# Another order for GpSimd's sums and gate weights, and another spread of the modulation's pieces, in a two-layer hybrid diffusion backbone

## The chip, the cores and the metric

The kernel runs on one core of a Trainium2 chip, as one program. The metric is the device time of one execution in microseconds (us). Before the change it is 4155.64 us, the median of three runs (4154.57 to 4156.17).

## The reference, cut to what matters

All arithmetic is in float32. There are two layers. Each runs 512 latent tokens and 256 context tokens of width 1024; the last layer needs the context only as far as the scan, so from its branches on it works on 512 columns, while layer 0 works on 768.

```
for l in range(2):
    sh1, sc1, g1, sh2, sc2, g2 = split(silu(c) @ w_mod[l] + b_mod[l], 6)     # the modulation
    h  = rms_norm(x) * (1 + sc1) + sh1
    z  = h @ w_in[l]                                # one projection, split among the branches and gates
    a  = rwkv(z)                                    # A: bidirectional delta-rule scan
    b  = silu(layer_norm(depthwise_conv(u * sigmoid(v)))) @ conv_out       # B: u, v columns of z
    s  = (u2 * (w_s @ layer_norm(v2) + b_s)) @ sgu_out                     # C: u2, v2 = gelu(columns of z)
    g  = sigmoid(gate columns of z)                 # three gates of 1024
    x += g1 * ((a @ rwkv_out * g[0] + b * g[1] + s * g[2]) @ w_merge)
    x += g2 * swiglu(rms_norm(x) * (1 + sc2) + sh2)
out = rms_norm(x)
```

`layer_norm` takes a mean and a mean of squares over 512 channels. The modulation is a matrix product of one vector with a 1024 x 6144 matrix, once for each layer and stream.

## The kernel before, in words

The kernel writes its own order for every engine and its own semaphores; nothing is scheduled for it. Activations lie with channels on the 128 partitions and tokens along the free axis, in one large tile named `arena`.

Weights come as one stream of chunks of 512 KB (`w_stream`), in the order in which TensorE uses them, into a ring of four slots. SyncE loads chunk n into slot n mod 4 (`load_chunk`, L743) as soon as chunk n - 4 is free (`loads`, L788), strictly in stream order. A chunk is free when the last matmul that reads it is done.

The change is in the branch phase, which follows the scan in both layers. Its order on TensorE is the list that `whole_flow` (L246) writes; the stream's order of chunks (`flow_chunks`), the order of marks on GpSimd (`names_branch`, list `g`) and the loops of the engines are all read from that list. Its entries are:

- `cb`, `ca` (conv gate and value), `su`, `sv` (the spatial unit's u and v): one tile of 128 output channels each. `project` (L692, its matmul is L697) runs eight matmuls of 128x512 and, in layer 0, eight more of 128x256 over the same chunk, so a tile's chunk is free when the tile ends.
- `m1.0`, `m1.1`, ...: one piece of the modulation, which has its own chunk and two short matmuls (L846). Layer 0 has 48 pieces in its flow, layer 1 has 32. `t1`, `t2`, ... turn a finished third (L858).
- `G00`, `G10`, ...: a pair of gate tiles as seven half-size products of sums (L1389, in the order 1, 6, 5, 7, 2, 3, 4). `Gbi` is branch b, pair i. GpSimd forms the four sums of weight halves that products 5, 6, 7 and 3 need (`gate_weights`, lines 2747 to 2759) from the two chunks, and VectorE combines the results (L2539). The first chunk of a pair is free after product 2, the fifth of seven, the second after product 4, the last.
- `smean`, `svar`, `cmean`, `cvar`: means over channels for the two layer norms, as a matmul with ones (also L697). Their inputs are sums over four channel tiles on GpSimd (`summed`, L2729): `sa` (values of `sv`), `sq` (their squares), `ya` (conv outputs), `yq` (their squares).
- `tr`, `sp` (L1419, L1428): the spatial unit's transposes and products.
- `p0x`, `p2x`, `p1x`: output projections of the branches A, C and B for channel tile x (also L697). VectorE multiplies each by its gate (`part`, L2534). For B and C it writes into one of two buffers in turn, so the third such part waits until GpSimd has added the first (`merge_add`, L2780) to the merged sum. `p02` takes the PSUM tile that VectorE's part of `p10` frees.

GpSimd works through one list: `sa`, weights of `G00`, `sq`, weights of `G10`, `ya`, weights of `G20`, weights of `G01`, `yq`, and then for each entry of the flow from `G01` on either the weights of a pair two ahead or the additions. ScalarE reloads the scan's output from DRAM in parts at the ends of `su3` and of the `sv` tiles, and loads the spatial unit's parameters after `cb3`, on its own DMA queue.

Of the kernel before, what the change touches and what calls it, by code (L numbers as in the profile page):

```python
# [109 lines left out]
CU, VTK, M0 = (12, 13, 15, 18), (14, 16, 17, 19), (55, 52, 53, 54, 14, 16, 17, 19)  # L110
# [135 lines left out]
def whole_flow(l):  # L246


    out = []
    mods = iter([f"m{m}.{q}" for m in mod_thirds(l) for q in range(MOD_ITEMS)])  # L250

    def entry(name, n=0):
        out.extend([name] + list(itertools.islice(mods, n)))

    for name in ("cb2", "ca2", "cb3", "su3", "ca3", "sv0", "sv1", "sv2", "sv3"):
        entry(name, 2)
    entry("smean")
    out.append(f"t{mod_thirds(l)[0]}")
    out.extend(itertools.islice(mods, 2))
    entry("G00")  # L260
    entry("svar", 6)
    for j in range(CT):
        entry(f"tr{j}")
    for j in range(CT):
        entry(f"sp{j}")
    entry("p00", 2)
    entry("G10", 4)
    entry("p01")
    out.append(f"t{mod_thirds(l)[1]}")
    for name in ("cmean", "G20", "cvar", "G01", "p20", "p21", "p10", "p11"):  # L270
        entry(name)
    for i in range(1, KT // 2):
        a, b = 2 * i, 2 * i + 1
        if i > 1:
            entry(f"G0{i}", 2)
        else:
            out.extend(itertools.islice(mods, 2))
        entry(f"p0{a}", 1)
        entry(f"G1{i}", 2)
        entry(f"p0{b}", 1)  # L280
        entry(f"G2{i}", 2)
        for name in (f"p2{a}", f"p2{b}", f"p1{a}", f"p1{b}"):
            entry(name)
        if l == 0 and i == 2:
            out.append("t3")
    assert next(mods, None) is None
    return out
# [7 lines left out]
def merge_flow(l):  # L295
    flow = whole_flow(l)
    return flow[flow.index("p00"):]
# [32 lines left out]
def names_branch(l):  # L330
    a = list(GELU_EARLY) + ["cb2", "cb3", "su3"] + [f"sv{j}" for j in range(CT)]
    a += [f"ssq{j}" for j in range(CT)] + ["G00c", "sln", "sr"] + [f"sn{j}" for j in range(CT)] + [f"tr{j}" for j in range(CT)]
    a += ["G00l", "G00h", "G00r"] + [f"G10{x}" for x in "clhr"] + [f"csq{j}" for j in range(CT)] + [f"G20{x}" for x in "clhr"]
    a += ["cln", "cr", "G01c"] + [f"cs{j}" for j in range(CT)] + [f"G01{x}" for x in "lhr"]
    a += [f"{n}{x}" for n in pairs_of_gates(l)[4:] for x in "clhr"]
    v, early = [], LAST_TURN_TAPS[l][1]
    for j in range(CT):
        v += [f"u{j}"] if j >= 2 else []
        for n in range(len(conv_taps(l))):
            if (j, n) == ((1, early) if early < len(conv_taps(l)) else (2, 0)):  # L340
                at = len(v) - (j == 2)
                v[at:at] = ["h1", "h2", "h3", "h4"]
            v += [f"y{j}_{n}"] + [x for x in SIDE[l].get((j, n), []) if x[:3] != "mod"]
    v += [f"{x}{j}" for j in range(CT) for x in ("sp", "uv")]
    v += ["p00"] + [f"G10{x}" for x in COMBINED] + ["p01"] + [f"cc{j}" for j in range(CT)] + [f"G20{x}" for x in COMBINED]
    v += [f"G01{x}" for x in COMBINED[:4]] + [f"cn{j}" for j in range(CT)] + [f"G01{x}" for x in COMBINED[4:]]
    for n in whole_flow(l)[whole_flow(l).index("G01") + 1:]:
        v += [f"{n}{x}" for x in COMBINED] if n[0] == "G" else [n] if n[0] == "p" else []
    gates = [[f"{n}w{k}" for k in (1, 2, 3, 4)] for n in pairs_of_gates(l)]
    g = SUMS[:3] + gates[0] + SUMS[3:6] + gates[1] + SUMS[6:9] + gates[2] + gates[3] + SUMS[9:]  # L350
    after = iter(gates[4:])
    for n in merge_flow(l)[merge_flow(l).index("G01"):]:
        if n[0] == "G":
            g += next(after, [])
        elif n[:2] in ("p1", "p2"):
            g += [n.replace("p", "m")]
    pe = list(GELU_EARLY)
    for n in whole_flow(l):
        pe += [f"{n}.{k}" for k in GATE_PRODUCTS] if n[0] == "G" else [n] if n[0] != "t" or n[1] == "r" else []
    return dict(PE=pe, A=a, V=v, G=g)  # L360
# [38 lines left out]
def build(nc, x_in, c_in, w_stream, ups_in, par_in, const_in, scanmask_in, sgu_w_in, sgu_b_in, out):  # L399
# [3 lines left out]
    with ExitStack() as st:  # L403
# [2303 lines left out]
        def _(pool):  # L2707
# [8 lines left out]
            def branch_phase(l):  # L2716
# [48 lines left out]
                gate_weights("G10")  # L2765
                summed("ya", lambda j: V.at(f"y{j}_{len(conv_taps(l)) - 1}"), NT, [CY + j for j in range(CT)])
                gate_weights("G20")
                gate_weights("G01")
                summed("yq", lambda j: A.at(f"csq{j}"), CU[0], CU)
                before = {}  # L2770

                def merge_add(name):
# [9 lines left out]
                added = [x for x in parts_of_merge() if x[1] != "0"]  # L2782
                flow = merge_flow(l)
                upcoming = iter(pairs[4:])
                for name in flow[flow.index("G01"):]:
                    if name[0] == "G":
                        following = next(upcoming, None)
                        if following:
                            gate_weights(following)
                    elif name in added:  # L2790
                        merge_add(name)

            def ffn_phase(l):

# [184 lines left out]
```

## Time and profile before

| | |
|---|---|
| time, median of 3 runs | 4155.64 us (4154.57 to 4156.17) |
| the profiled execution's own time | 4153.69 us |
| its span, first to last instruction | 4151.6 us |
| mean granted TensorE clock | 0.983 of full speed |
| TensorE busy with matmuls | 3931.3 us (95%) |
| VectorE, ScalarE, GpSimd busy | 39%, 27%, 10% |
| DMA | 294.16 MB, mean 71 GB/s |
| weight chunks, issued by SyncE | 472 of 512 KB, median 3.7 us from issue to landing |

All times are those of one profiled execution. A row of the timeline gives the start in us from the span's beginning, the duration, engine, line, operation and shapes, how many equal instructions it merges, and in brackets how long the engine sat idle before it and what ended that. A float32 matmul appears as two records, so a tile of 16 matmuls reads x32. The branch phase lies at about 1043 to 1640 us in layer 0 and 3267 to 3663 us in layer 1.

### The profile page before, as it was taken

The page shows a single profiled execution, that of the slowest core. Times are in us where ns is not written, and L with a number is a line of the kernel's source. Part 1 is how long each engine was busy: PE and PEld are TensorE (multiplying, and loading weights), DVE is VectorE, ACT ScalarE, POOL GpSimd, SP SyncE. Part 2 cuts the span into 40 slices and gives each one's busy share as a digit, 9 for nine tenths or more (in the row PEclk, how much of TensorE's full clock was granted, in tenths as well). Part 3 has the DMA queues.
Part 4 walks back from the last instruction along what each step waited for, and adds up shares of the span by engine and source line. Part 5 has one row for each costly group of instructions (what it writes and reads, how often), then busy time and mean ns, then how long its engine had stood idle before and what let it go on. Part 6 is the DMA issues. An engine that isn't in the chain of part 4 may idle for free.

```text
span 4151.6 us, 111541 instructions
## 1 busy us (share of the span) xinstructions
PE 3931.3 (95%) x51440; PEld 2573.0 (62%) x51440; DVE 1622.4 (39%) x2677; ACT 1141.2 (27%) x2005; POOL 426.1 (10%) x340
## 2 busy tenths in 40 slices
PE   7999999999987999999999989999998988999999
PEld 3566666666544555655545656666665445678887
DVE  3656666654941111322210255655554411132211
ACT  3444444442021000200000244544443211020100
POOL 0000000000022221122200000000000022314410
PEclk9999999999999999999999999999999999999999
DMA  5000000000431323211123400000010342242245
GB/s 201 25 8 24 24 24 24 29 27 26 160 121 47 95 82 93 82 55 61 61 76 102 145 25 9 23 23 23 23 33 28 129 168 63 84 142 90 90 132 155
DMA packets 80943, 294.16 MB, mean 71 GB/s; under 512 B 9184, under 2 KB 13536, under 8 KB 80096
## 3 DMA queue, kind: packets, MB, share of 16 engines
q1 hardware_dynamic: 72576, 252.74, 19.3%
q10 hardware_dynamic: 6624, 29.04, 1.8%
q8 instruction: 408, 6.68, 0.7%
q0 software_dynamic: 1280, 5.24, 0.3%
q14 instruction: 55, 0.45, 0.0%
HBM read 273.36 MB, written 13.63 MB: 69 GB/s over the span
## 4 chain that ended last, share of the span: by engine, by line
PE 89%; ACT 4%; issue 2%; DVE 2%; DMA 2%; POOL 1%; ACTq 0%; SPq 0%; DVEq 0%; POOLq 0%
PE psum L1078 16%; PE psum L1525 15%; PE psum L1481 12%; PE psum L962 11%; PE psum L697 11%; PE psum L1389 9%; PE psum L974 5%; PE psum L1110 2%; PE psum L688 2%; PE psum L922 2%; DMA ring<-w_stream_in 2%; PE psum L940 1%; PE psum L846 1%; ACT arena L1888 1%; ACT L1556 0%
## 5 line engine op out<-in xcount | busy, mean ns | idle before, releaser
L1078 PEld LDWEIGHTS psum<-arena 32*32 32x32 f32 (+3 forms) x40512 | 695.5, 117 | 357.7 <-issue 282.7
L1078 PE MATMUL psum<-arena 32*32 32x32 f32 (+4 forms) x40512 | 787.2, 207 | 87.2 <-issue 54.6
L962 PE MATMUL psum<-arena,ring 128*128 128x512 f32 (+1 forms) x1408 | 572.4, 523 | 5.4 <-issue 2.9
L1481 PE MATMUL psum<-arena,ring 128*128 128x256 f32 (+1 forms) x1920 | 518.1, 432 | 0.0
L697 PE MATMUL psum<-arena,ring 128*128 128x512 f32 (+1 forms) x1264 | 472.9, 532 | 33.5 <-DVE arena L2534 24.1
L1481 PEld LDWEIGHTS psum<-arena,ring 128*128 128x128 f32 x1920 | 364.8, 190 | 153.5 <-issue 116.2
L697 PEld LDWEIGHTS psum<-arena,ring 128*128 128x128 f32 x1264 | 241.9, 193 | 265.3 <-issue 208.0
L1525 PE MATMUL psum<-arena 128*128 128x384 f32 (+1 forms) x1344 | 368.6, 432 | 0.0
L962 PEld LDWEIGHTS psum<-arena,ring 128*128 128x128 f32 x1408 | 239.3, 190 | 145.1 <-issue 118.7
L1525 PEld LDWEIGHTS psum<-arena 128*128 128x128 f32 x1344 | 255.4, 190 | 106.4
L1525 PE MATMUL psum<-arena,ring 128*128 128x384 f32 (+1 forms) x1008 | 278.5, 432 | 0.0
L1525 PEld LDWEIGHTS psum<-arena,ring 128*128 128x128 f32 x1008 | 191.5, 190 | 79.6
L2713 POOL DMA_DIRECT2D ya_spill<-arena x16 | 8.8, 550 | 2215.4 <-DVE arena L2368 2215.4
L2651 DVE TENSOR_TENSOR arena<-psum,arena 128x384 f32<-128x384 f32 (+1 forms) x210 | 99.2, 489 | 315.6 <-PE psum L1525 315.6
L1389 PE MATMUL psum<-arena 128*128 128x384 f32 (+1 forms) x768 | 216.4, 435 | 1.0 <-POOL arena L2750 0.9
L2633 DVE SCALAR_TENSOR_TENSOR arena<-psum,mod,arena 128x256 f32<-128x256 f32 x80 | 37.2, 482 | 433.6 <-PE psum L1481 433.6
L1389 PEld LDWEIGHTS psum<-arena 128*128 128x128 f32 x768 | 147.4, 192 | 63.5 <-issue 2.8
L1389 PE MATMUL psum<-arena,ring 128*128 128x384 f32 (+1 forms) x576 | 173.2, 445 | 12.1 <-DMA ring<-w_stream_in 9.0
L1556 ACT ACT_TABLE_LOAD x102 | 130.9, 1283 | 185.5 <-PE psum L974 85.5
L2192 DVE TENSOR_TENSOR arena<-arena 128x768 f32<-128x768 f32 x192 | 175.1, 931 | 11.3 <-ACT arena L1785 6.4
L2175 DVE SCALAR_TENSOR_TENSOR arena<-arena,par 128x255 f32<-128x255 f32 (+18 forms) x296 | 166.1, 595 | 5.4
L2539 DVE TENSOR_TENSOR arena<-psum,arena 128x384 f32<-128x384 f32 (+1 forms) x120 | 56.7, 489 | 268.3 <-PE psum L1389 268.2
(153 smaller groups left out, 3760.7 us busy)
## 6 DMA issues: line engine op xcount, KB each, us to landing
ring<-w_stream_in SPq DMA_DIRECT2D x472, 512.0 KB, 3.7
x_spill<-arena ACTq DMA_DIRECT2D x2, 3072.0 KB, 8.7
arena<-x_spill ACTq DMA_DIRECT2D x16, 384.0 KB, 6.6
arena<-ya_spill ACTq DMA_DIRECT2D x6, 768.0 KB, 6.1
ring<-w_stream_in ACTq DMA_DIRECT2D x8, 512.0 KB, 6.3
arena<-x_in ACTq DMA_DIRECT2D x1, 3072.0 KB, 14.1
arena<-ups_in SPq DMA_DIRECT2D x16, 192.0 KB, 2.4
ya_spill<-arena POOLq DMA_DIRECT2D x8, 384.0 KB, 7.1
```

Source lines behind the costliest of these rows:

```text
L688: last[x] = eng.matmul(psum[:, tiles[x], a - c0:b - c0], lhsT=lhs[x][k], rhs=rhs[k][:, a:b], start=(k == 0), stop=(k == KT - 1), skip_grou ...
L697: mm = eng.matmul(psum[0:lhs[k].shape[-1], tile, a - off:b - off], lhsT=lhs[k], rhs=rhs[k][:, a:b], start=(k == 0), stop=(k == len(lhs) - ...
L962: mm = pe.matmul(bank(j, z=b - a), lhsT=w[k], rhs=hs[k][:, a:b], start=(k == 0), stop=(k == KT - 1))
L974: pe.matmul(bank(b, z=z - a), lhsT=lhs, rhs=rhs[:, a:z], start=True, stop=True).then_inc(ev.sem, 2 if skip else 1)
L1078: return pe.matmul(out, lhsT=lhs, rhs=rhs, start=start, stop=stop, skip_group_check=True)
L1389: mm = pe.matmul(bank(FREE_BANK[i], z=m), lhsT=left[:, k * P:k * P + P], rhs=right[:, k], start=(k == 0 and i != 2), stop=(k == 3), skip_g ...
L1481: mm = pe.matmul(psum[:, tile, a - c0:b - c0], lhsT=w, rhs=mov[k][:, a:b], start=(k == 0), stop=(k == len(mov) - 1), skip_group_check=True)
L1525: mm = pe.matmul(bank(b, z=m), lhsT=left[:, k * P:k * P + P], rhs=right[:, k], start=(k == 0 and i != 2), stop=(k == 3), skip_group_check= ...
L1556: act.add_instruction(mybir.InstLoadActFuncSet(name=nc.get_next_instruction_name(), engine=act.engine, act_func_set_id=n))
L2175: return dve.scalar_tensor_tensor(out=out, in0=in0, scalar=w, in1=out, op0=ALU.mult, op1=ALU.add)
L2192: dve.tensor_tensor(out, a, b, ALU.mult).then_inc(ev.sem, 1)
L2651: dve.tensor_tensor(out, x, y, op).then_inc(*V.mark(name))
```

## The change

Two tables of order change, and nothing is computed otherwise.

In `whole_flow`, each of the first eight tiles (`cb2` to `sv2`) is followed by three pieces of the modulation instead of two (`sv3` keeps two). The two pieces between `t1` and `G00` go, `svar` is followed by two instead of six, and `G10` by two instead of four. The counts up to `p01` are the same, 32.

On GpSimd, `yq` comes ahead of the weights of `G01`, and the weights of `G11` come behind the additions of `p20`, `p21`, `p10` and `p11` instead of ahead of them. Later weights keep their places.

```diff
     for name in ("cb2", "ca2", "cb3", "su3", "ca3", "sv0", "sv1", "sv2", "sv3"):
-        entry(name, 2)
+        entry(name, 2 if name == "sv3" else 3)
     entry("smean")
     out.append(f"t{mod_thirds(l)[0]}")
-    out.extend(itertools.islice(mods, 2))
     entry("G00")
-    entry("svar", 6)
+    entry("svar", 2)
...
     entry("p00", 2)
-    entry("G10", 4)
+    entry("G10", 2)
     entry("p01")
...
-    g = SUMS[:3] + gates[0] + SUMS[3:6] + gates[1] + SUMS[6:9] + gates[2] + gates[3] + SUMS[9:]
+    g = SUMS[:3] + gates[0] + SUMS[3:6] + gates[1] + SUMS[6:9] + gates[2] + SUMS[9:] + gates[3]
     after = iter(gates[4:])
-    for n in merge_flow(l)[merge_flow(l).index("G01"):]:
-        if n[0] == "G":
+    for n in merge_flow(l)[merge_flow(l).index("G01") + 1:]:
+        if n[:2] in ("p1", "p2"):
+            g += [n.replace("p", "m")]
+        if n[0] == "G" or n == "p11":
             g += next(after, [])
-        elif n[:2] in ("p1", "p2"):
-            g += [n.replace("p", "m")]
...
                 gate_weights("G20")
+                summed("yq", lambda j: A.at(f"csq{j}"), CU[0], CU)
                 gate_weights("G01")
-                summed("yq", lambda j: A.at(f"csq{j}"), CU[0], CU)
...
-                for name in flow[flow.index("G01"):]:
-                    if name[0] == "G":
+                for name in flow[flow.index("G01") + 1:]:
+                    if name in added:
+                        merge_add(name)
+                    if name[0] == "G" or name == "p11":
                         following = next(upcoming, None)
                         if following:
                             gate_weights(following)
-                    elif name in added:
-                        merge_add(name)
```

The file after the change is one line shorter from L267 on, so L846 reads L845 there, L697 reads L696 and so on.

How instructions stand now is shown at three places of layer 0. The first is TensorE at the first tiles; the rows run from the end of the pieces behind `cb2` to the start of `cb3` (before) and from `ca2` to the start of `cb3` (after). `weights_in_n` is the semaphore of ring slot n. Before:

```order
L846 MATMUL psum<-ring,arena 32x512
L697 MATMUL psum<-arena,ring 128x512 [waits weights_in_2]
L697 MATMUL psum<-arena,ring 128x512 x7
L697 MATMUL psum<-arena,ring 128x256 x8
L846 MATMUL psum<-ring,arena 32x512 [waits weights_in_3]
L846 MATMUL psum<-ring,arena 32x512
L846 MATMUL psum<-ring,arena 32x512 [waits weights_in_0]
L846 MATMUL psum<-ring,arena 32x512
L697 MATMUL psum<-arena,ring 128x512 [waits weights_in_1,branch0_A]
```

After:

```order
L696 MATMUL psum<-arena,ring 128x512 [waits weights_in_3]
L696 MATMUL psum<-arena,ring 128x512 x7
L696 MATMUL psum<-arena,ring 128x256 x8
L845 MATMUL psum<-ring,arena 32x512 [waits weights_in_0]
L845 MATMUL psum<-ring,arena 32x512
L845 MATMUL psum<-ring,arena 32x512 [waits weights_in_1]
L845 MATMUL psum<-ring,arena 32x512
L845 MATMUL psum<-ring,arena 32x512 [waits weights_in_2]
L845 MATMUL psum<-ring,arena 32x512
L696 MATMUL psum<-arena,ring 128x512 [waits weights_in_3,branch0_A]
```

Before, one tile is in slot 2 and the next in slot 1; after, both are in slot 3, and so are all nine tiles from `cb2` to `sv3`.

The second place is TensorE behind the last products of `G10`, up to the start of `p01`. Before:

```order
L1389 MATMUL psum<-arena,ring 128x384 x3
L846 MATMUL psum<-ring,arena 32x512 [waits weights_in_1]
L846 MATMUL psum<-ring,arena 32x512
L846 MATMUL psum<-ring,arena 32x512 [waits weights_in_2]
L846 MATMUL psum<-ring,arena 32x512
L846 MATMUL psum<-ring,arena 32x512 [waits weights_in_3]
L846 MATMUL psum<-ring,arena 32x512
L846 MATMUL psum<-ring,arena 32x512 [waits weights_in_0]
L846 MATMUL psum<-ring,arena 32x512
L697 MATMUL psum<-arena,ring 128x512 [waits weights_in_1,branch0_V]
```

After:

```order
L1388 MATMUL psum<-arena,ring 128x384 x3
L845 MATMUL psum<-ring,arena 32x512 [waits weights_in_3]
L845 MATMUL psum<-ring,arena 32x512
L845 MATMUL psum<-ring,arena 32x512 [waits weights_in_0]
L845 MATMUL psum<-ring,arena 32x512
L696 MATMUL psum<-arena,ring 128x512 [waits weights_in_1,branch0_V]
```

Before, `p01` shares its slot with the first of the four pieces; after, with the first chunk of `G10`, which is free after the fifth of its seven products.

The third place is GpSimd from the weights of `G01` to the first additions; 2747 to 2759 are the weights, 2729 is `yq`, 2780 the additions. Before:

```order
L2747 TENSOR_TENSOR arena<-ring 128x512 [waits branch0_PE,weights_in_0,weights_in_1]
L2750 TENSOR_TENSOR arena<-arena,ring 128x512 [waits branch0_G]
L2754 TENSOR_TENSOR arena<-ring 128x512 [waits branch0_PE]
L2759 TENSOR_TENSOR arena<-ring,arena 128x512 [waits branch0_G,branch0_PE]
L2729 TENSOR_TENSOR arena<-arena 128x768 [waits branch0_A]
L2729 TENSOR_TENSOR arena<-arena 128x768 [waits branch0_G,branch0_A] x2
L2747 TENSOR_TENSOR arena<-ring 128x512 [waits branch0_PE,weights_in_0,weights_in_1]
L2750 TENSOR_TENSOR arena<-arena,ring 128x512 [waits branch0_G]
L2754 TENSOR_TENSOR arena<-ring 128x512 [waits branch0_PE]
L2759 TENSOR_TENSOR arena<-ring,arena 128x512 [waits branch0_G,branch0_PE]
L2780 TENSOR_TENSOR arena<-arena 128x768 [waits branch0_V] x2
L2780 TENSOR_TENSOR arena<-arena 128x768 [waits branch0_V,branch0_G] x2
```

After:

```order
L2728 TENSOR_TENSOR arena<-arena 128x768 [waits branch0_A]
L2728 TENSOR_TENSOR arena<-arena 128x768 [waits branch0_G,branch0_A] x2
L2746 TENSOR_TENSOR arena<-ring 128x512 [waits branch0_PE,weights_in_0,weights_in_1]
L2749 TENSOR_TENSOR arena<-arena,ring 128x512 [waits branch0_G]
L2753 TENSOR_TENSOR arena<-ring 128x512 [waits branch0_PE]
L2758 TENSOR_TENSOR arena<-ring,arena 128x512 [waits branch0_G,branch0_PE]
L2779 TENSOR_TENSOR arena<-arena 128x768 [waits branch0_V] x2
L2779 TENSOR_TENSOR arena<-arena 128x768 [waits branch0_V,branch0_G] x2
L2746 TENSOR_TENSOR arena<-ring 128x512 [waits branch0_PE,weights_in_0,weights_in_1]
L2749 TENSOR_TENSOR arena<-arena,ring 128x512 [waits branch0_G]
L2753 TENSOR_TENSOR arena<-ring 128x512 [waits branch0_PE]
L2758 TENSOR_TENSOR arena<-ring,arena 128x512 [waits branch0_G,branch0_PE]
```

`yq` now stands ahead of four operations that wait for TensorE and for two chunks, and the four additions stand ahead of the next four.

## Rows read from the trace of the kernel before

**Rows 1.** The chain that ended last, by engine (the page's part 4).

```profile
PE 89%; ACT 4%; issue 2%; DVE 2%; DMA 2%; POOL 1%; ACTq 0%; SPq 0%; DVEq 0%; POOLq 0%
```

**Rows 2.** Timeline of TensorE, columns as above: first tiles of both layers.

```profile
1076.88 1.07 PE L846 MATMUL psum<-ring,arena 128*32 128x512 f32 x8
1077.88 10.59 PE L697 MATMUL psum<-arena,ring 128*128 128x512 f32 x32
...
3275.29 7.13 PE L697 MATMUL psum<-arena,ring 128*128 128x512 f32 x16
```

**Rows 3.** Timeline of TensorE around `G10`, layer 0, then layer 1.

```profile
1205.15 1.06 PE L846 MATMUL psum<-ring,arena 128*32 128x512 f32 x8
1208.85 4.17 PE L1389 MATMUL psum<-arena,ring 128*128 128x384 f32 x8 [2.63 <-DMA ring<-w_stream_in]
...
3392.67 1.97 PE L1389 MATMUL psum<-arena,ring 128*128 128x256 f32 x8 [2.64 <-DMA ring<-w_stream_in]
```

**Rows 4.** DMA issues (KB, us to landing) at ends of `cb2`, `cb3`, `sv0`, `sv2`.

```profile
ring<-w_stream_in SPq DMA_DIRECT2D x1, 512.0 KB, 3.6
...
ring<-w_stream_in SPq DMA_DIRECT2D x1, 512.0 KB, 5.7
...
ring<-w_stream_in SPq DMA_DIRECT2D x1, 512.0 KB, 4.9
...
ring<-w_stream_in SPq DMA_DIRECT2D x1, 512.0 KB, 5.6
```

**Rows 5.** Timeline of TensorE from the end of `G10` to `p01`, both layers.

```profile
1228.77 1.91 PE L846 MATMUL psum<-ring,arena 128*32 128x512 f32 x12
...
1235.73 13.12 PE L697 MATMUL psum<-arena,ring 128*128 128x512 f32 x32 [2.13 <-DMA ring<-w_stream_in]
...
3406.06 1.91 PE L846 MATMUL psum<-ring,arena 128*32 128x512 f32 x12
...
3412.77 10.00 PE L697 MATMUL psum<-arena,ring 128*128 128x512 f32 x16 [1.80 <-DMA ring<-w_stream_in]
```

**Rows 6.** Timeline of TensorE: `cvar`, both layers, and layer 1's first product of `G01`.

```profile
1274.73 2.62 PE L697 MATMUL psum<-arena,const 128*128 128x512 f32 x4 [4.91 <-POOL arena L2729]
...
3441.47 1.10 PE L697 MATMUL psum<-arena,const 128*128 128x512 f32 x2 [4.14 <-POOL arena L2729]
3442.40 3.53 PE L1389 MATMUL psum<-arena,ring 128*128 128x256 f32 x8
```

**Rows 7.** Timeline of GpSimd, layer 0: `yq`, first weight of `G11`, additions.

```profile
1268.64 1.81 POOL L2729 TENSOR_TENSOR arena<-arena 128x768 f32<-128x768 f32 x1
...
1325.89 1.26 POOL L2747 TENSOR_TENSOR arena<-ring 128x512 f32<-128x512 f32 x1 [51.30 <-DMA ring<-w_stream_in]
...
1330.98 7.09 POOL L2780 TENSOR_TENSOR arena<-arena 128x768 f32<-128x768 f32 x4
```

**Rows 8.** Timeline of TensorE: `p02`, both layers.

```profile
1333.93 13.53 PE L697 MATMUL psum<-arena,ring 128*128 128x512 f32 x32 [14.76 <-DVE arena L2534]
...
3479.93 8.87 PE L697 MATMUL psum<-arena,ring 128*128 128x512 f32 x16 [7.54 <-DVE arena L2534]
```

**Rows 9.** Timeline of TensorE: first product of `G00`, both layers.

```profile
1154.64 2.82 PE L1389 MATMUL psum<-arena,ring 128*128 128x384 f32 x8 [1.80 <-DMA ring<-w_stream_in]
...
3347.85 3.75 PE L1389 MATMUL psum<-arena,ring 128*128 128x256 f32 x8 [1.95 <-DMA ring<-w_stream_in]
```

**Rows 10.** Timeline: transposes on TensorE, what they wait for on ScalarE, both layers.

```profile
1178.67 3.79 ACT L2000 ACTIVATE arena<-arena,par 128x768 f32<-128x768 f32 x4 [1.03 <-DVE arena L2521]
...
1182.71 5.69 PE L1419 MATMUL psum<-const,arena 128*128 128x128 f32 x48
...
3367.37 2.93 ACT L2000 ACTIVATE arena<-arena,par 128x512 f32<-128x512 f32 x4 [0.76 <-DVE arena L2521]
...
3372.92 4.50 PE L1419 MATMUL psum<-const,arena 128*128 128x128 f32 x32
```

**Rows 11.** Busy us by engine, granted clock, DMA share, GB/s around `p01`, layer 0.

```profile
1230.00:1240.00 10.00, 6.01 (x13) 1.99 (x10) 0.00 (x0) 0.91 (x2) 1.54 (x2) 0.70 0.68 256
```

## The prediction

> **What bounds the kernel now.** The chain that ended last comes first: TensorE holds 89% of it [rows 1], so a us counts where TensorE idles or runs at a lower clock, and any other engine only through what it keeps TensorE waiting for. Next come TensorE's timelines of the branch phase in both layers, the only place where instructions change order. The first tiles run without idle: 10.59 us a tile in layer 0, 7.13 in layer 1, and two pieces of the modulation between tiles in 1.0 us (1076.88 to 1077.88) [rows 2]. The idle comes later, and the bracket of each row names who ended it: the weight stream before `G00`, `G10` and `p01` [rows 3, 5, 9], GpSimd's `yq` before `cvar` [rows 6], and VectorE, itself behind GpSimd, before `p02` [rows 8].
>
> **What each tile now waits for.** A chunk goes into the slot that the chunk four places earlier leaves. Before, three chunks stood from tile to tile, so the next tile's weights went into another slot, free before the current tile began. Now there are four: from `cb2` to `sv3` every tile waits on the same slot's semaphore, as the order shows, so the next tile's chunk can only be issued when the current tile has ended. That is eight times in each layer.
>
> The trace has this case: `G10`'s second chunk goes into `p00`'s slot. `p00` ends and two pieces start at 1205.15, `G10` starts at 1208.85, 3.7 us later, of which 2.63 are idle; layer 1 has 2.64 [rows 3]. The chunks that were issued at the ends of the first tiles give the latency there: 3.6 us for one that is alone, 5.7 when the spatial unit's parameters are loaded beside it (`cb3`), 4.9 beside a reload of 384 KB, 5.6 beside one of 768 KB [rows 4]. With 0.1 us to TensorE's start, the eight tiles that have a successor in this slot take 3 x 3.7 (`cb2`, `ca2`, `ca3`) + 5.8 (`cb3`) + 2 x 5.0 (`su3`, `sv0`) + 2 x 5.7 (`sv1`, `sv2`) = 38.3 us from tile end to tile start, where 8 x 1.0 = 8.0 stood. The third piece lies inside. That is +30.3 a layer, taken for both: **+60.6 us**. From below, were each landing the lone 3.7, it is 16 x 2.7 = 43; from above, with 5.8 each, 77. I take the rows tile by tile, since the same reloads are issued at the same tile ends.
>
> **What the new gaps cost in clock.** Beside the pieces' 1.6 us, the gaps idle for 2.1 us (three a layer) to about 4.2. Around `p01` the granted clock was 0.70 over 10 us [rows 11], so TensorE spent part of that stretch at 1.2 GHz and not at 2.4, after two short waits with one piece between. What a fall costs is read from pairs of equal shape. `p01` took 13.12 and 10.00 where 10.59 and 7.13 are usual, 2.5 and 2.9 more [rows 2, 5]; `p02` 2.9 and 1.7 more [rows 2, 8]. The first product of `G10` in layer 0 took 4.17 against 2.82, 1.4 more, and in layer 1 nothing, 1.97 [rows 3, 9]. Layer 1's first products of `G00` and `G01` took 3.75 and 3.53 against 1.97, 1.8 and 1.6 more [rows 3, 6, 9]. `cvar` in layer 0 took 2.62 for four records where layer 1 took 1.10 for two of 512 columns (1.65 by columns), 1.0 more [rows 6]. `G00` in layer 0, after 1.80 idle, lost nothing [rows 9]. So a gap near 2 us costs 0 to 1.4, and I take 1.0, for six gaps; a longer one 1.0 to 2.9, and I take 2.0, for ten. **+26 us**, with ends of 0 and 16 x 2.9 = 46.
>
> The Trainium skill, page "TensorE: Matmul & The Clock Gate", section "HAM oscillation — how this bites in real kernels", tells of a kernel that waited for a DMA before each K-tile and so started every single one at the low clock. The trace agrees at `p01` and `p02`, and not at `G10` of layer 1 [rows 3]. It speaks against this change, and what it would make of the sum is the second rival.
>
> **What the moved pieces take away elsewhere.** Between `t1` and `G00` two pieces (1.0) and the wait behind them go (1.80 and 1.95, to which layer 1 adds the 1.8 of clock) [rows 9]: -2.8 and -4.8. What is late next is `G00`'s second chunk itself, whose slot `sv3` frees, so this may be a us less. Behind `svar` four pieces and their waits go, and the transposes can start when ScalarE has written the first of its four tiles: a quarter of 3.79 after 1178.67, at 1179.6 instead of 1182.71; in layer 1 at 3368.1 instead of 3372.92 [rows 10]. That is -3.1 and -4.8, but TensorE idles there for over 3 us, so I set +2.0 of clock against each. Behind `G10`, from its end to `p01`, 6.96 and 6.71 us pass [rows 5]. Now `p01`'s chunk takes the slot that `G10`'s fifth product frees, and is loaded while the last two run; two pieces remain, 1.0 us. -6.0 and -5.7, and the clock's 2.5 and 2.9 with them: -8.5 and -8.6.
>
> **What GpSimd's order takes away.** `yq` began at 1268.64, behind the weights of `G01`, and `cvar` waited 4.91 and 4.14 us for it [rows 6, 7]. Its inputs were there long before: ScalarE's squares follow `cmean`. With `yq` ahead, `cvar` follows `G20` directly, and `G01`'s weights run under `G20`'s last product and `cvar`. -4.9 and -4.1, with 1.0 and 1.6 of clock: -5.9 and -5.7. `p02` waits for the part of `p10`, that for the addition of `p20`, and GpSimd stood in front of that addition waiting for the chunks of `G11`: 51.30 us idle, weights at 1325.89, additions at 1330.98 [rows 7]. With the additions first, the part of `p10` is done while TensorE runs `p11`, and `p02` follows. -14.8 and -7.5, with 2.9 and 1.7 of clock: -17.7 and -9.2 [rows 8]. What is queued behind the additions now are `G11`'s weights, four operations of 1.3 us; `p02` on TensorE, 10.59 and 7.13 us, covers them. Should it not, `G11` would start up to 5 us late.
>
> **The sum.** Gains: 2.8 + 3.1 + 8.5 + 5.9 + 17.7 = 38.0 in layer 0 and 4.8 + 4.8 + 8.6 + 5.7 + 9.2 = 33.1 in layer 1, together 71.1 (56.7 of waits and moved pieces, 14.4 of clock). Losses: 60.6 + 26 + 4.0 = 90.6. Net +19.5 us on the profiled execution's 4153.69 us (span 4151.6, 2.1 around it): 4173. The median of the runs is 2 us above that execution, so I predict **4175 us**, 0.5% slower.
>
> With c for the mean clock cost of the 18 gaps (16 tiles, two transposes), the net is 60.6 - 71.1 + 18c = -10.5 + 18c. The forecast has c = 1.7. A measurement of this kernel can tell about 0.2%, 8.3 us, from no change, so it is slower from c = 1.04 on and faster below c = 0.12.
>
> **Rivals.**
> - *The clock holds through the gaps.* The one mechanism that ends on the other side: with c = 0 the time is 4155.6 - 10.5 = 4145 us. For it: `G10` in layer 1 and `G00` in layer 0 lost nothing after 2.64 and 1.80 us idle [rows 3, 9]. Against it: ten of the 16 gaps are longer, and every longer wait in the rows cost clock. Chance 0.06.
> - *Every gap pays in full*, as where each tile starts cold: c = 2.5, the mean of `p01` and `p02` in both layers, gives +34.5, 4190 us. For it: the gaps repeat every 12 to 16 us. Against: `G10` in layer 1. Chance 0.15. The section of the Trainium skill named above would make this of it.
> - *Gains and losses cancel.* c between 0.12 and 1.04, or landings nearer the lone 3.6 us at the reloading tiles: 4147 to 4164 us. Chance 0.12.
> - *The next tile's chunk is hidden anyway*, so the change does not lose what I say: 4155.6 - 71.1 + 4 = 4089 us. Against it stands that SyncE issues in stream order and waits for the slot. Chance 0.02.
> - The forecast itself, 4164 to 4185 us: 0.65.
>
> **How the numbers follow.** Slower by over 0.2%: 0.65 + 0.15 = 0.80; within 0.2%: 0.12; faster: 0.06 + 0.02 = 0.08. The range for 8 in 10 takes in the clock's ends from c of about 0.8 to 2.5 and an error of a few us in landings: 4160 to 4192 us.
>
> **What would show it.** In the profile after, the rows of the tiles `ca2` to `sv3` should carry a wait of about 2 to 4.3 us ended by the weight stream, eight in each layer, with pieces of x12 before them, and SyncE's chunk should be issued at each tile's end. The granted clock should be below 1.00 in most stretches of 10 us of these tiles. `cvar` and `p02` should have no wait on GpSimd or VectorE of over 1 us, and `p01` should start within 1.5 us of `G10`. The forecast is wrong if the tiles follow without idle, if they idle but keep their 10.59 and 7.13 us, or if `p02` still waits.

## The result, and the profile after

The changed kernel takes 4186.88 us (median of four runs, 4184.76 to 4189.07) where the kernel before took 4155.91 beside it: a ratio of 1.0070, 95% interval 1.0053 to 1.0088. A second, larger comparison (labelled changed_again below) gives 4190.83 against 4166.15 us, 1.0054 with an interval of 1.0041 to 1.0067, or +22.5 us by that ratio. The forecast was 4175 us, +19.5. The change makes the kernel slower, by the mechanism that the prediction named; where the numbers part is told below.

The chain of waits by engine, which was led by TensorE with 89% [rows 1], after the change:

```profile
PE 87%; ACT 4%; DVE 4%; issue 3%; DMA 2%; POOL 0%; ACTq 0%; DVEq 0%; POOLq 0%
```

The group of the tiles' products in the costliest groups (busy us, mean ns of one, then the idle time just ahead and what ended most of it), first of the kernel before:

```profile
L697 PE MATMUL psum<-arena,ring 128*128 128x512 f32 (+1 forms) x1264 | 472.9, 532 | 33.5 <-DVE arena L2534 24.1
```

and of the changed kernel:

```profile
L696 PE MATMUL psum<-arena,ring 128*128 128x512 f32 (+1 forms) x1264 | 482.5, 541 | 54.1 <-DMA ring<-w_stream_in 44.0
```

The idle time changes its owner: of the 24.1 us that VectorE's gate step (`part`, L2534) ended, 1.8 are left, and the weight stream ends 44.0, where it ended 3.9. The products themselves, equal in number and shape, take 9.6 us longer.

Where it happens, on TensorE's timeline of layer 0 (the first tiles, which followed each other without idle in [rows 2]):

```profile
1059.25 1.91 PE L845 MATMUL psum<-ring,arena 128*32 128x512 f32 x12
1063.00 10.59 PE L696 MATMUL psum<-arena,ring 128*128 128x512 f32 x32 [1.84 <-DMA ring<-w_stream_in]
1073.52 1.91 PE L845 MATMUL psum<-ring,arena 128*32 128x512 f32 x12
1077.47 12.25 PE L696 MATMUL psum<-arena,ring 128*128 128x512 f32 x32 [2.04 <-DMA ring<-w_stream_in]
1089.65 1.91 PE L845 MATMUL psum<-ring,arena 128*32 128x512 f32 x12
1094.75 12.18 PE L696 MATMUL psum<-arena,ring 128*128 128x512 f32 x32 [3.19 <-DMA ring<-w_stream_in]
...
1143.22 13.54 PE L696 MATMUL psum<-arena,ring 128*128 128x512 f32 x32 [3.30 <-DMA ring<-w_stream_in]
...
1162.82 12.25 PE L696 MATMUL psum<-arena,ring 128*128 128x512 f32 x32 [4.22 <-DMA ring<-w_stream_in]
...
1180.88 13.48 PE L696 MATMUL psum<-arena,ring 128*128 128x512 f32 x32 [3.97 <-DMA ring<-w_stream_in]
...
1307.02 1.45 PE L696 MATMUL psum<-arena,const 128*128 128x512 f32 x4
...
1349.62 10.59 PE L696 MATMUL psum<-arena,ring 128*128 128x512 f32 x32
```

Three pieces (x12), then a wait, eight times; six of the eight tiles are longer than 10.59 us. The brackets name the weight stream at seven of the eight and VectorE at the other, `ca3` (2.83 us, not shown); its chunk had landed only 0.14 us before it began, as at its neighbours, so there too the stream alone would have held it as long. The last two rows are `cvar` and `p02`: the brackets of [rows 6, 8], 4.91 and 14.76 us, are gone.

### The profile page after: what moved, and what is told of

Same layout as the page of the kernel before. It is cut to its first block, busy times and chain, and to the rows that moved or that the text cites. A ratio compares the mean times of both kernels' runs of the same rounds, so it can differ in the third digit from the quotient of the medians.

```text
span 4187.0 us, 111541 instructions
## 1 busy us (share of the span) xinstructions
PE 3947.0 (94%) x51440; PEld 2586.4 (62%) x51440; DVE 1620.1 (39%) x2677; ACT 1140.5 (27%) x2005; POOL 425.5 (10%) x340
## 4 chain that ended last, share of the span: by engine, by line
PE 87%; ACT 4%; DVE 4%; issue 3%; DMA 2%; POOL 0%; ACTq 0%; DVEq 0%; POOLq 0%
PE psum L1077 16%; PE psum L1524 15%; PE psum L1480 12%; PE psum L961 12%; PE psum L696 11%; PE psum L1388 8%; PE psum L973 5%; DMA ring<-w_stream_in 2%; PE psum L1109 2%; PE psum L687 2%; PE psum L921 2%; DVE arena L2174 2%; PE psum L939 1%; ACT arena L1887 1%; ACT L1555 0%
## 5 line engine op out<-in xcount | busy, mean ns | idle before, releaser
L961 PE MATMUL psum<-arena,ring 128*128 128x512 f32 (+1 forms) x1408 | 575.5, 525 | 7.6 <-issue 5.0
L696 PE MATMUL psum<-arena,ring 128*128 128x512 f32 (+1 forms) x1264 | 482.5, 541 | 54.1 <-DMA ring<-w_stream_in 44.0
L696 PEld LDWEIGHTS psum<-arena,ring 128*128 128x128 f32 x1264 | 245.7, 197 | 292.6 <-issue 256.0
L2650 DVE TENSOR_TENSOR arena<-psum,arena 128x384 f32<-128x384 f32 (+1 forms) x210 | 99.2, 489 | 315.6 <-PE psum L1524 315.6
L1388 PE MATMUL psum<-arena,ring 128*128 128x384 f32 (+1 forms) x576 | 173.1, 445 | 10.7 <-DMA ring<-w_stream_in 7.6
L1577 ACT ACTIVATE arena<-arena 128x256 f32<-128x256 f32 (+1 forms) x80 | 37.0, 478 | 449.8 <-DVE arena L2632 432.4
```

Source lines behind the costliest of these rows:

```text
L696: mm = eng.matmul(psum[0:lhs[k].shape[-1], tile, a - off:b - off], lhsT=lhs[k], rhs=rhs[k][:, a:b], start=(k == 0), stop=(k == len(lhs) - ...
L961: mm = pe.matmul(bank(j, z=b - a), lhsT=w[k], rhs=hs[k][:, a:b], start=(k == 0), stop=(k == KT - 1))
L1388: mm = pe.matmul(bank(FREE_BANK[i], z=m), lhsT=left[:, k * P:k * P + P], rhs=right[:, k], start=(k == 0 and i != 2), stop=(k == 3), skip_g ...
L2650: dve.tensor_tensor(out, x, y, op).then_inc(*V.mark(name))
```

## Where the time went, by stretch

The start of the first piece behind `cb2` and the start of the output projection (TensorE's timelines) cut the span into parts without a changed instruction and the two branch phases behind `cb2`. In us, from the profiled execution of each kernel:

| kernel | start to `cb2`'s end, layer 0 | branch, layer 0 | branch, layer 1 | both branches | all the rest |
|---|---|---|---|---|---|
| before | 1053.9 | 564.8 | 388.7 | 953.5 | 3198.1 |
| before_again | 1059.3 | 561.7 | 388.3 | 950.0 | 3207.2 |
| changed | 1059.2 | 572.1 | 402.7 | 974.9 | 3212.1 |
| changed_again | 1060.0 | 570.4 | 400.5 | 970.9 | 3217.9 |
| order_only | 1054.4 | 539.7 | 370.0 | 909.6 | 3208.8 |
| squares_first | 1058.1 | 554.9 | 381.5 | 936.4 | 3212.9 |
| spread_only | 1059.8 | 595.4 | 415.7 | 1011.1 | 3218.1 |
| two_and_four | 1059.8 | 558.9 | 387.7 | 946.6 | 3210.3 |
| reload_late | 1057.9 | 556.6 | 385.5 | 942.0 | 3210.5 |
| fill_half | 1062.6 | 559.9 | 386.9 | 946.8 | 3210.0 |
| two_a_tile_c | 1056.1 | 534.5 | 364.0 | 898.5 | 3203.6 |

The branch phases grew by 21.4 us in the first pair of profiles and by 20.9 in the second; the forecast's net was 19.5. The two profiles of one kernel differ by 3.5 and 4.0 us there, so paired crosswise it is 17.4 and 24.9, and a difference of 4 us between two profiles shows nothing by itself. The rest differs by 14.0 and 10.7 us, with the same instructions. A part of that can't be the change's doing: the stretch up to `cb2` lies ahead of all that it moves, and differs by 5.4 us.

## The experiments

**The kernels again.**

> The kernel before, unchanged, for its profile. From 0 to the end of cb2 in layer 0, and in layer 1 from the end of the FFN to cb2, the five profiles so far have the same instructions and differ by 6 and 14 us, with that of before the shortest in both. If this is the execution's own variation, this profile lies elsewhere in the spread, near 1057 and 1003 us against 1053.9 and 996.4, and its branch phases agree with those of before within 2 us. Rival: the changed kernel makes the scan slower; then this one repeats 1054 and 996.

> The changed kernel, unchanged, for its profile and a closer ratio. Branch phases as in its first profile (365.9 and 228.6 us); if the scan's 14 us were variation, the ratio comes out nearer to 1.005 (21 us, what the branch phases differ by) than to 1.0085 (35 us).

The kernel before came out at 1.0004 (0.9992 to 1.0016) of itself, with 3207.2 us of rest where its first profile had 3198.1, the lowest of all profiles here. So the rest varies from one execution to the next, by 9 us for this one kernel, and differs by up to 20 in the table. Its branch phases were to agree within 2 us and differ by 3.5; those of the changed kernel differ by 4.0. The scan shows the variation in waits that nothing visible ends (`issue`), other ones in each profile, with falls of the clock behind them (granted 0.87 from 170 to 180 us before, 0.86 and 0.83 from 160 to 180 us in the changed kernel). Before:

```profile
167.91 0.74 PE L1078 MATMUL psum<-arena 32*32 32x32 f32 x64 [2.40 <-issue]
```

and changed:

```profile
159.45 0.95 PE L1077 MATMUL psum<-arena 32*32 32x32 f32 x50 [2.19 <-issue]
...
172.58 0.87 PE L1077 MATMUL psum<-arena 32*32 32x32 f32 x64 [2.47 <-issue]
```

What releases these waits was not tried. The ratio of 1.0054 agrees with the branch phases' 21 us. That some us of the rest behind layer 0's branches belong to the change is not excluded: the two profiles of the changed kernel and spread_only, which has the same pieces, are among the five longest of all fourteen (3212.1 to 3218.1), but squares_first and two_a_tile_b, without those gaps, have 3212.9 and 3214.8.

**GpSimd's order alone.** Edit on the kernel before: the two hunks of the change in GpSimd's program and its table row, not the pieces.

> The kernel before with GpSimd's new order alone (value squares ahead of the weights of G01, the additions of each group ahead of the next weights); the pieces stay where they were. If the two parts of the change are independent, the prediction's terms stand: cvar gives 5.9 and 5.7, p02 17.7 and 9.2 us, 4155.9 - 38.5 = 4117 us, cvar and p02 without a wait on GpSimd or VectorE. Rival: the waits only move, to the weights of G11 that now come behind the additions and to the clock; then p02's group ends at most 20 us earlier over both layers, and the time is 4135 us or more.

Measured 4121.96 against 4162.86 us, 0.9902 (0.9886 to 0.9919): 41 us less, 38.5 expected. `cvar` and `p02` have no wait in either layer, and `p02` is as long as its neighbours:

```profile
1269.70 1.45 PE L697 MATMUL psum<-arena,const 128*128 128x512 f32 x4
...
1300.78 10.59 PE L697 MATMUL psum<-arena,ring 128*128 128x512 f32 x32 [1.05 <-DVE arena L2534]
1311.30 1.06 PE L846 MATMUL psum<-ring,arena 128*32 128x512 f32 x8
1312.29 10.59 PE L697 MATMUL psum<-arena,ring 128*128 128x512 f32 x32
```

The weights of `G11`, now behind the additions, make nobody wait. The rival falls.

**One step of that order.**

```diff
+ summed("yq", ...)
  gate_weights("G01")
- summed("yq", ...)
```

> The kernel before with one step of GpSimd's order alone: the value squares ahead of the weights of G01; the additions stay behind the weights of G11. If the terms add up as the prediction took them, cvar's waits go (4.91 and 4.14 us, with 1.0 and 1.6 of clock) and p02 keeps its waits of 14.8 and 7.5: 11.6 us less, 0.28%, and the rest of the order's 41 us belongs to the additions. Rival: GpSimd's additions wait for the chunks of G11, which are tied to an earlier point, so p02 starts when it did and its wait grows by what cvar gave: 0 to 3 us less.

Measured 0.9963 (0.9949 to 0.9976), 4150.77 against 4164.82; the branches are 14 to 17 us shorter, a little more than the 11.6 expected. `p02` keeps its whole wait:

```profile
1328.59 13.22 PE L697 MATMUL psum<-arena,ring 128*128 128x512 f32 x32 [14.85 <-DVE arena L2534]
```

So the two terms add up: what was ahead of `cvar` is a gain of its own, 14 us by the medians, and the larger part of the 41 is the additions'.

**The pieces alone.** Edit on the kernel before: `whole_flow` as changed, GpSimd as before.

> The kernel before with the pieces spread as in the changed kernel, GpSimd's order as before. If the shared slot is what costs, the tiles from ca2 to sv3 wait for the stream eight times a layer for 2 to 4.3 us exactly as in the changed kernel, with the same long tiles, and the time is the changed kernel's 4187 plus the 38 us of the order: about 4225 (by the prediction's own terms 4214). Rival: much of the changed kernel's loss comes from GpSimd's order, whose gains are smaller than forecast: then this one is below 4205. The scan stages, in which no instruction differs, tell besides whether their 14 us in the changed kernel's profile belong to the change: if they do, they are here too, at the same places.

Measured 4222.55 against 4162.86, 1.0146 (1.0129 to 1.0163): +60 us. The prediction's own terms gave +58; adding the order's 38 to the changed kernel's first time gave +69, too much. With order_only that makes -41 + 60 = +19 for both parts, near what the changed kernel shows: the parts are independent but for a few us. The rest is 3218.1 us here, as long as in changed_again, so the expectation's question whether those us belong to the change stays open.

**Slot or number of pieces.** Edit on the changed kernel:

```diff
- entry(name, 2 if name == "sv3" else 3)
+ entry(name, 4 if name in ("ca2", "su3", "sv0", "sv2") else 2)
```

> The changed kernel with as many pieces between cb2 and sv3, but two and four in turn instead of three each. After two pieces the next tile's chunk goes into a slot that was free before the tile began; after four it goes into the slot of the first of the four. If the shared slot sets the gaps, four of the eight tiles in each layer (sv0, sv2, ca2, su3 are followed by four pieces) show a wait, about 6 to 7 us from tile end to tile start, partly in front of the fourth piece, and the four others none: some 22 + 8 us a layer over the kernel before where the changed kernel has 43, so 26 us less than the changed kernel, 4165 us. Rival: the number of pieces (the stream) sets the loss: all eight tiles wait, the time stays near 4190.

Measured 0.9987 of before (0.9976 to 0.9998), 4157.31 against 4160.44 us; branches 28 and 24 us shorter than in the changed kernel's two profiles. The expected 26 us are there, with as many pieces from `cb2` to `sv3`. Tiles behind two pieces start without idle; behind four, the fourth piece waits, and mostly the tile too, 6.2 to 7.4 us from tile end to tile start (here 6.9):

```profile
1059.83 1.07 PE L845 MATMUL psum<-ring,arena 128*32 128x512 f32 x8
1060.83 10.59 PE L696 MATMUL psum<-arena,ring 128*128 128x512 f32 x32
1071.35 1.91 PE L845 MATMUL psum<-ring,arena 128*32 128x512 f32 x12
1075.32 1.14 PE L845 MATMUL psum<-ring,arena 128*32 128x512 f32 x4 [2.07 <-DMA ring<-w_stream_in]
1078.22 12.92 PE L696 MATMUL psum<-arena,ring 128*128 128x512 f32 x32 [1.76 <-DMA ring<-w_stream_in]
1091.07 1.07 PE L845 MATMUL psum<-ring,arena 128*32 128x512 f32 x8
1092.07 10.59 PE L696 MATMUL psum<-arena,ring 128*128 128x512 f32 x32
```

It is the slot, not the amount that is streamed. The Trainium skill, page "Perfetto Trace Analysis", section "Optimization Strategy", reads the same gap repeating on the engine that should be full as a sign that there may be too few buffers for the next tile. Here the buffers are as many as before; where the tiles fall in their turn decides.

**What the reloads beside the chunks cost.** Edit on the changed kernel: ScalarE's five `reload_y` stand behind the loop over `sv`, not behind `su3` to `sv3`.

> The changed kernel with ScalarE's five reloads of y issued behind sv3 instead of behind the tiles su3 to sv3. If the longer gaps are longer because a reload runs beside the chunk, the waits of sv1, sv2 and sv3 (3.3, 4.2 and 4.0 us) fall to those of ca2 and sv0, 1.8 us, and that of su3 (3.2, spatial unit's parameters beside it) stays; that is 6 us a layer of waits, and some clock: 12 to 18 us less, about 4175. The reloads run beside the chunks of G00 then and may cost 2 to 3 us there. Rival: the landing is long for the chunk's own sake: the waits stay.

Measured 0.9991 (0.9977 to 1.0006), 4157.61 against 4160.44. The waits of `ca3` and of `sv1` to `sv3` fall to 1.8 to 2.1 us, that of `su3` (parameters of the spatial unit beside it) stays:

```profile
1091.59 11.96 PE L696 MATMUL psum<-arena,ring 128*128 128x512 f32 x32 [3.18 <-DMA ring<-w_stream_in]
...
1153.58 10.56 PE L696 MATMUL psum<-arena,ring 128*128 128x512 f32 x32 [1.83 <-DMA ring<-w_stream_in]
1164.07 1.91 PE L845 MATMUL psum<-ring,arena 128*32 128x512 f32 x12
1167.90 10.56 PE L696 MATMUL psum<-arena,ring 128*128 128x512 f32 x32 [1.92 <-DMA ring<-w_stream_in]
```

Expected were 12 to 18 us; the branches are 33 and 29 us shorter than in the changed kernel's two profiles. From tile end to tile start it is 6.8 and 7.1 us less a layer, near the 6 expected; the tiles' excess length fell from 21.7 to 7.8 us, which was sized too small; and `G00` paid nothing. The other 5 us lie behind `sv3`; against the second profile they are 1.5.

**The clock by itself.** Edit on the changed kernel, ahead of the wait for the tile's chunk; the products compute nothing that is used:

```diff
+ for _ in range(FILL[l].get(name, 0)):
+     pe.matmul(psum[:, tile, 0:512], lhsT=ident, rhs=hs[0][:, c0:c0 + 512], start=True, stop=True, ...)
  arrived(pe, key, chunk[name])
```

> The changed kernel with extra products in front of each tile from ca2 to sv3 (4 to 12 of 128x512 on a bank that the tile itself overwrites, as long as the idle time of that gap or a little less), so TensorE waits for the same chunks but does not idle. They compute nothing that is used. If the longer tiles are the clock's answer to the idle time, the tiles come back to 10.59 and 7.13 us: 12.4 and 9.3 us of the profile, 4187 - 22 = 4165 us, and the granted clock is 1.00 through the tiles. Rival: the tiles are long for another reason (weights, memory), they stay as long and the time is 4187 or, by the extra products, up to 5 more.

Measured 4211.31 us, 1.0117 (1.0102 to 1.0132): slower than the changed kernel, because a product took 0.86 us and not 0.43 (a float32 product is two records), so the fill outlasted the waits. The tiles, though, were all 10.48 and 7.03 us. With half as many:

> As the kernel with filled gaps, with half as many extra products (2 to 5 before a tile), since one took 0.86 us and not 0.43: 1.7 to 4.3 us, about what TensorE idled there. They compute nothing that is used. If the longer tiles are the clock's answer to the idle, the tiles keep 10.5 and 7.1 us and start when they did: the changed kernel less 20 us, some 4167. Rival: less than 5 us, as the extra products cost what the clock gives back.

Measured 0.9983 (0.9973 to 0.9993), 4159.77 against 4166.15; beside changed_again 31 us less. The branches are 24 and 28 us shorter than in the two profiles of the changed kernel. Tiles start as late as there, but run at full clock; that is 21 to 22 of these us, and the others lie behind `sv3` in layer 1, where fewer products ran at the low clock too (`G20`'s first took 1.89 us against 2.94). The tile `sv1`, from 1141.42 to 1151.90 us, with what stands beside it:

```profile
1140.00:1160.00 20.00, 19.58 (x61) 9.35 (x60) 16.56 (x29) 0.81 (x1) 2.04 (x1) 1.00 0.56 212
```

Of the last three numbers the first is the granted clock (ahead of them stand busy us and count by engine). The changed kernel without fill, in two windows of 10 us there:

```profile
1140.00:1150.00 10.00, 6.78 (x9) 2.90 (x10) 9.68 (x20) 0.00 (x0) 0.00 (x0) 0.66 0.60 238
1150.00:1160.00 10.00, 8.60 (x36) 4.57 (x34) 4.76 (x10) 0.81 (x1) 1.80 (x1) 1.00 0.20 54
```

So the longer tiles are the clock's answer to the idle time: it falls from 2.4 GHz to 1.2, and the 0.66 of the window in which `sv1` starts is 1.00 again in the next, before the tile ends.

**A better place for the pieces.** Edits on the changed kernel, GpSimd's new order kept, pieces behind tile or step:

| | `cb2` to `sv2` | `sv3` | `G00` | `svar` | `p00` | `G10` |
|---|---|---|---|---|---|---|
| changed | 3 | 2 | 0 | 2 | 2 | 2 |
| two_a_tile | 2 | 3 | 3 | 5 | 3 | 2 |
| two_a_tile_b | 2 | 4 | 4 | 4 | 2 | 2 |
| two_a_tile_c, `G00` and `G10` filled | 2 | 3 | 3 | 6 | 2 | 2 |

> The changed kernel with two pieces again behind the tiles cb2 to sv2, so that the next tile's chunk goes into another slot, and the moved pieces elsewhere: three behind sv3, G00 and p00, five behind svar, two behind G10. If the shared slot alone costs, the tiles follow each other without idle at 10.59 and 7.13 us, and of the 71 us of gains about 59 are left: 38.5 of GpSimd's order, 16 at p01, 4 at G00 and svar; 4155.9 - 59 = 4097 us, faster than both kernels. Rival: the tile stage is slow for another reason (the added order on GpSimd, a stream that is busy): the tiles still idle, and the time stays above 4140.

0.9886 (0.9869 to 0.9902): 49 us less, 59 expected. The tiles have no idle, as the slot's rule says; a third piece behind `p00` was a mistake, since it puts both chunks of `G10` behind `p00`'s end:

```profile
1219.22 5.24 PE L1388 MATMUL psum<-arena,ring 128*128 128x384 f32 x8 [4.68 <-DMA ring<-w_stream_in]
```

> The changed kernel with two pieces behind the tiles cb2 to sv2, four behind sv3, G00 and svar, two behind p00 and G10. In the variant with three behind p00, G10 waited 4.6 us for both of its chunks, with the first product at the low clock, and the fourth and fifth piece behind svar waited 2.5 and 0.6 us. By the shared slot's rule both go: G10 waits 2.6 us as in the kernel before (2.4 us less, clock besides), the pieces behind svar run inside the wait for ScalarE; G00 waits about 1 us more. About 8 us less than that variant: 48 + 8 = 56 us under the kernel before. Rival: G00's longer wait takes it all back, 48 under it.

0.9883 (0.9870 to 0.9897), 48 us less, 56 expected: a miss in the total, though `G10`'s wait fell to 2.83. The fourth piece behind `sv3` and behind `G00` waits for its own slot, 3.90 and 1.94 us. The branches are 5 us shorter than in the first variant, and the rest of this profile was 9 us longer.

> Two pieces behind the tiles cb2 to sv2, three behind sv3 and G00, six behind svar, two behind p00 and G10, GpSimd's new order; and in front of G00 and G10 extra products into the bank that the first product overwrites, 1.4 and 2.1 us in layer 0, 2.8 and 2.4 in layer 1, which compute nothing that is used. Against the first variant with two pieces a tile: G10's wait 2.6 instead of 4.6 us, first products of G00 and G10 at 2.8 and 1.9 us: 4.5 us less in layer 0 and 6 in layer 1, and 1 us more behind svar: some 57 us under the kernel before. Rival: the clock falls elsewhere for it, and it stays at 48 to 50 under.

0.9869 (0.9853 to 0.9885), 4104.16 against 4160.44: 56 us less, 57 expected, and the lowest ratio of all, ahead of both kernels (the intervals of the three variants overlap). The first product of `G10` is back at its full speed behind its fill (L1374):

```profile
1212.50 2.20 PE L1374 MATMUL psum<-arena,const 128*128 128x384 f32 x6
1215.35 2.82 PE L1393 MATMUL psum<-arena,ring 128*128 128x384 f32 x8 [0.64 <-DMA ring<-w_stream_in]
```

## Why the prediction came out as it did, point by point

- **Tile gaps.** Forecast 38.3 us a layer from tile end to tile start; measured 38.5 and 38.9 (first piece's start to tile's start, summed), in the second profile 38.6 and 38.0. SyncE issued each of these chunks of layer 0 0.1 us after the tile ahead had ended. Tile by tile the terms were off by up to 0.7: `su3` 5.1 and 5.4 where 5.8 was taken, `sv2` 6.1 and 6.2 where 5.7 was. That the slot causes them is shown by two_and_four, that the long ones are the reloads' by reload_late.
- **Clock of the tiles.** Forecast 26, measured 21.7 (12.4 and 9.3, tile lengths over 10.59 and 7.13) and 21.9 in the second profile. The ten long waits cost 20.1 and 20.2, where 20 was taken; the six short ones 1.7 in each, where 6 was. This is the step that failed: the 1.0 us for a wait near 2 us, a size taken from single rows, where the twelve such waits of the two profiles cost 0.3 on average. One row of one execution is no price: in before_again `G10` of layer 1, whose 1.97 after 2.64 idle the prediction had read as no loss [rows 3], took 3.75, and `G10` of layer 0, whose 4.17 it had read as a loss of 1.4, took 2.82.

```profile
3397.74 3.75 PE L1389 MATMUL psum<-arena,ring 128*128 128x256 f32 x8 [2.86 <-DMA ring<-w_stream_in]
```

  The transposes paid 2.15 and 2.17 each in the first profile, 1.5 and 1.2 in the second, 2.0 taken. So c was about 1.45, in the second profile 1.4, not 1.7. The check that the clock be below 1.00 in most stretches of 10 us held in layer 1 (7 of 10, from 3300 to 3400 us) and failed in layer 0 (7 of 14, from 1060 to 1200). The Trainium skill's page "TensorE: Matmul & The Clock Gate", section "HAM oscillation — how this bites in real kernels", has every K-tile start cold behind its wait for data; here that held for all long waits of the tiles and for few of the short ones. The rival of 2.5 us for each gap falls by the measured 1.45, though 4186.88 us lies nearer to its 4190 than to 4175; what brought the number there is told under the base.
- **GpSimd's order.** -38.5 forecast, -41 measured alone.
- **`G00`, transposes, `p01`.** `p01` gave what was forecast: it follows `G10` within 1.0 us, at 10.59 and 7.13 us. `G00` gave 2.7 and 3.2 us of 2.8 and 4.8, since in layer 1 its first product stayed at 3.75 us. The transposes start 1.9 us earlier after `G00`'s start in layer 0 (3.1 forecast; `G00`'s seven products have a new wait of 0.66 for VectorE among them, as they have in order_only, where no piece moved) and 4.5 in layer 1 (4.8).
- **What was not seen.** From `sv3`'s end to the output projection layer 0 gained 35.6 us (36.0 by the forecast's terms), layer 1 only 26.2 (31.1); by the second profiles of both kernels it is 33.1 and 28.4. Beside `G00`, a new wait stands there in layer 1: `cmean` waits for VectorE's turned modulation, and `G20` starts at the low clock (granted 0.66 from 3473 to 3478 us).

```profile
3463.90 7.13 PE L696 MATMUL psum<-arena,ring 128*128 128x512 f32 x16
3470.87 0.95 PE L857 MATMUL psum<-const,arena 128*128 128x8 f32 x8
3473.39 1.81 PE L696 MATMUL psum<-arena,const 128*128 128x512 f32 x2 [1.56 <-DVE a_mod L2105]
3474.99 2.94 PE L1388 MATMUL psum<-arena,ring 128*128 128x256 f32 x8
```

  In order_only the same step waits 0.56, and `G20`'s first product takes 1.89. VectorE is not late, its operation is long. First the changed kernel, with GpSimd's weights of `G20` beside it, then the kernel before:

```profile
3472.04 1.26 POOL L2753 TENSOR_TENSOR arena<-ring 128x512 f32<-128x512 f32 x1
3472.16 1.17 DVE L2105 SCALAR_TENSOR_TENSOR a_mod<-mod,par 128x16 f32<-128x16 f32 x1
...
3423.89 0.17 DVE L2106 SCALAR_TENSOR_TENSOR a_mod<-mod,par 128x16 f32<-128x16 f32 x1
```

  With `p01` so soon behind `G10`, this operation now meets the forming of `G20`'s weights. In layer 1, seven of all fourteen profiles have it start while a GpSimd operation has 0.4 us or more to run; in these it takes 0.44 to 1.17 us and ends 0.03 us behind that operation. In the seven others it takes 0.17. That GpSimd's operation holds it back is what these rows suggest; no run moved it alone. The prediction asked what is late next behind `G00` and the additions, not behind `p01`.
- **The base.** The losses were some 3.5 us smaller than forecast (61.4 + 21.7 against 60.6 + 26), the gains 5.4 smaller (61.7 against 67.1, the transposes' clock taken off): 21.4 against 19.5 in the branches. That the two errors nearly cancel is luck. The other 10 us up to 4186.88 lie outside the branches, where the prediction set all the rest equal to the profiled execution of before, the quickest of all fourteen profiles there. In the second comparison, by its ratio, they are 1.6, so most of them look like variation between executions; whether some belong to the change stays open. By the closer ratio the same forecast, put on 4155.6, would be compared with 4178.

## What to carry to other kernels

Where a ring of n buffers serves a fixed pattern of big and small chunks, write down the slot of every big one: a period equal to n puts them all in one slot, and each is fetched only when the one before has ended. Two kernels' profiles have to be cut into changed and unchanged stretches first; what differs in the unchanged ones is no effect to explain. Where a wait can't be moved, products that nobody uses may be cheaper than the clock.

## What the runs showed of the hardware

In the two profiles of the changed kernel and in reload_late, 26 tiles follow a wait of 1.8 to 2.1 us: 21 of them ran at their usual length, five paid 1.7. All 22 behind 2.8 to 4.3 us paid, 1.4 to 2.95 us each. So equal short waits differ, by what no run shows, and none of these long ones came free. Useless products in the waits, 0.86 us each, kept the granted clock at 1.00 through all sixteen tiles and gave back 24 to 28 us, while their chunks landed no later. And a transfer on another queue is paid twice: the chunk beside it lands 1.0 to 2.4 us later (the waits of `ca3` and `sv1` to `sv3`, changed against reload_late), and the clock falls at the longer wait. Last, a VectorE operation of 0.17 us that runs beside one of GpSimd's gate weights ends just behind it, up to 1.0 us later.
